# A two-layer mixed decoder step on one core: first gain rows transposed on their own, convolution and output projection reordered

### What is the reference?

```python
def swiglu_ffn(h, w_in, w_out):
    gate, up = jnp.split(h @ w_in, 2, axis=-1)
    return (jax.nn.silu(gate) * up) @ w_out

def conformer_conv(h, prev, w_pw1, b_pw1, w_dw, b_dw, ln_g, ln_b, w_pw2, b_pw2):
    a, g = jnp.split(h @ w_pw1 + b_pw1, 2, axis=-1)
    u = a * jax.nn.sigmoid(g)
    u_ext = jnp.concatenate([prev.astype(u.dtype), u], axis=1)
    c = lax.conv_general_dilated(u_ext, w_dw[:, None, :], ...) + b_dw      # 31 taps, one channel each
    c = jax.nn.silu(layernorm(c, ln_g, ln_b))
    return c @ w_pw2 + b_pw2, u_ext[:, -(CONV_WIDTH - 1):]

for li in range(DEPTH):                                                    # 2 layers
    x = x + 0.5 * swiglu_ffn(rmsnorm(x, norms[li, 0]), ffn_w_in[li, 0], ffn_w_out[li, 0])
    h = rmsnorm(x, norms[li, 1])
    if li < N_A_LAYERS:
        y, st = conformer_conv(h, ...)
    else:
        q = (h @ attn_w_q[lb]).reshape(B, T, N_GROUPS, HEADS_PER_GROUP, HEAD_DIM)
        ...                                # three groups of dilated attention, merged by softmax of their lse
        y = merge_groups(outs, lses).reshape(B, T, ATTN_WIDTH) @ attn_w_o[lb]
    x = x + y
    x = x + 0.5 * swiglu_ffn(rmsnorm(x, norms[li, 2]), ffn_w_in[li, 1], ffn_w_out[li, 1])
```

### What does the change do?

At the start, the six norm rows get a semaphore and a transposition of their own, ahead of the input's; the other parameters are transposed behind the first products of the first unit. The first unit's weights are split in the order A1, SA, A2, SB in place of SA, SB, A1, A2, between the terms.

In the convolution block, half of the DMAs that write uV go to GpSimd's queue; VectorE's taps are spread anew over the tiles (4 between the two chunks of a tile, then 3 or 12 behind its gated input, in place of 5 and 5); four of the mean's sums move; the matmuls of the attention bias tables move behind the variance sums and use split fp32r operands, which GpSimd prepares; pw2's output tile 1 runs three steps behind tile 0.

The output projection runs in token halves: the first half's high and low parts are made, and its first two tiles computed, before the second half's; four pairs of banks take turns in place of two; terms lag the residuals by a step or two on ScalarE and VectorE.

```diff
@@ -603,7 +623,7 @@
                 sp.wait_ge(S["st_ready"], KD)
             if n >= 2:
                 sp.wait_ge(S["conv_mm"], n - 1)
-            for g in range(4):
+            for g in range(2):
                 for q in range(NQ):
                     sp.dma_start(uV[32 * q:32 * q + 32, n % 2, g, :], ucat[32 * g:32 * g + 32, ct, q:q + VW]
                                  ).then_inc(S[f"uv_in{n % 2}"], 16)
@@ -824,20 +844,40 @@
         for n in range(CP):
             taps(n)
 
+            pool.wait_ge(S["u_ready"], CD + n + 1)
+            if n == 0:
+                pool.wait_ge(S["st_ready"], KD)
+            for g in range(2, 4):
+                for q in range(NQ):
+                    pool.dma_start(uV[32 * q:32 * q + 32, n % 2, g, :],
+                                   ucat[32 * g:32 * g + 32, CD + n, q:q + VW]).then_inc(S[f"uv_gp{n % 2}"], 16)
+
...
         me.mark(nc.gpsimd.memset(relE[32:33, :], NEG))
         me.wait()
-        me.mark(nc.gpsimd.memset(sel[:], 0.0))
+        me.mark(nc.gpsimd.memset(sel[:].bitcast(f32), 0.0))
...
+        nc.gpsimd.tensor_copy(relEh[:], relE[:])
+        nc.gpsimd.tensor_copy(E1r[:], E1[:])
+        nc.gpsimd.tensor_copy(E2r[:], E2[:])
+        nc.gpsimd.tensor_copy(Ebadr[:], Ebad[:])
+        nc.gpsimd.tensor_copy(selmh[:], selm[:])
+        me.mark(nc.gpsimd.tensor_copy(relqh[:], relq[:]))
+        me.wait()
+        nc.gpsimd.tensor_tensor(relEl[:], relE[:], relEh[:].bitcast(f32), ALU.subtract)
+        me.mark(nc.gpsimd.tensor_tensor(relql[:], relq[:], relqh[:].bitcast(f32), ALU.subtract))
+        me.wait()
...
+                for x, rel in enumerate((relqh, relql)):
+                    dst = sel[q, x, tg, :, :].rearrange("p g (j x) -> p g j x", j=PAIRS)[:, :, :, t:t + NT + 1:NT]
+                    src = rel[q, :].rearrange("p (g j x) -> p g j x", g=3, j=PAIRS)
+                    nx = nc.gpsimd.tensor_copy(dst.rearrange("p g j x -> p (g j) x"),
+                                               src.rearrange("p g j x -> p (g j) x").bitcast(f32))
         nx.then_inc(S["sel_ready"], 1)
...
-        act.dma_start(parR[NORM:NORM + 6, :], I["norms"].rearrange("a b n -> (a b) n")).then_inc(S["par_in"], 16)
+        act.dma_start(parR[NORM:NORM + 6, :], I["norms"].rearrange("a b n -> (a b) n")).then_inc(S["norms_in"], 16)
+        act.dma_start(parR[W_DW:NPAR, :], I["conv_w_dw"][0]).then_inc(S["par_in"], 16)
...
                       ).then_inc(S["par_in"], 16)
         for row, name in ((B_DW, "conv_b_dw"), (LN_G, "conv_ln_g"), (LN_B, "conv_ln_b"), (B_PW2, "conv_b_pw2")):
             act.dma_start(parR[row:row + 1, :], I[name]).then_inc(S["par_in"], 16)
-        act.dma_start(parR[W_DW:NPAR, :], I["conv_w_dw"][0]).then_inc(S["par_in"], 16)
...
-        for k in range(4):
+        def x_tile(k):
             act.wait_ge(S["x_t"], k + 1)
             nc.scalar.copy(tokens(xT, k)[:, 0:SEQ], ps[:, X_BANK[k], :]).then_inc(S["xa_copied"], 1)
-        act.wait_ge(S["par_ready"], 1)
+
+        x_tile(0)
+        x_tile(1)
+        act.wait_ge(S["gain_ready"], 1)
         terms_high(0)
+        x_tile(2)
+        x_tile(3)
+        splits_high(0)
+        units_start(0, 0, ("A1",))
+        terms_high(1)
         units_start(0, 0, ("SA",))
-        terms_high(1)
-        splits_high(0)
-        units_start(0, 0, ("SB",))
-        token_sums(0)
         splits_high(1)
-        units_start(0, 0, ("A1", "A2"))
+        units_start(0, 0, ("A2", "SB"))
         terms_high(2)
-        token_sums(1, 2)
+        token_sums(0, 1)
         splits_high(2)
         terms_high(3)
-        token_sums(3, 4)
+        token_sums(2, 3)
         splits_high(3)
+        token_sums(4)
         feed_forward(0)
...
         conv_out(CP - 1)
-        act.wait_ge(S["b_mm"], 1)
-        for n in range(3):
-            a, b = n * 512, min(R_LEN, (n + 1) * 512)
-            nc.scalar.mul(Rsb[:, a:b], ps[0:24, 4 + n, 0:b - a], -1.0).then_inc(S["b_ev"], 1)
         for k in range(KD):
             act.wait_ge(S["cc_ready"], k + 1)
             if k >= 2:
@@ -1155,6 +1197,10 @@
         act.wait_ge(S["var_mm"], KD)
         nc.scalar.activation(rstd[:], pair(0), ACT.Sqrt, scale=1.0 / D, bias=eps[:, 0:1]
                              ).then_inc(S["lnstd_ready"], 1)
+        act.wait_ge(S["b_mm"], 1)
+        for n, (a, b) in enumerate(R_PIECE):
+            c = n * 512
+            nc.scalar.mul(Rsb[:, c:b], ps[0:24, 4 + n, c - a:b - a], -1.0).then_inc(S["b_ev"], 1)
...
         act.wait_ge(S["pv_mm"], UNITS - 1)
-        for c in range(2):
-            split_high(CB["wo"] + c, c, SIZE["wo"])
+        split_high(CB["wo"], 0, SIZE["wo"])
+        act.wait_ge(S["o_evac"], UNITS - 1)
+        for k in range(PAIRS):
+            nc.scalar.copy(oH[:, k, 0], oT[:, k, 0]).then_inc(S["h_h"], 1)
         act.wait_ge(S["t_dve"], TURN["o", NB - 1][2])
         act.wait_ge(S["o_evac"], UNITS)
         for k in range(PAIRS):
-            nc.scalar.copy(oH[:, k], oT[:, k]).then_inc(S["h_h"], 1)
-        units_start(3, 0, ("SA", "SB"))
-
-        for m in range(KD):
-            if m % 2 == 0:
-                c = m // 2 + 2
-                split_high(CB["wo"] + c, c % 4, SIZE["wo"] if c < 4 else NEXT_SIZE["wo"])
-            p, k = divmod(m, 2)
-            term_high(3, p, k)
-            square("ffn3_in", m)
-            for x in ((1,), (2, 3))[k]:
-                term_split_high(3, p, x)
-            if m == 4:
+            nc.scalar.copy(oH[:, k, 1], oT[:, k, 1]).then_inc(S["h_h"], 1)
+        split_high(CB["wo"] + 1, 1, SIZE["wo"])
+
+        for m in range(KD + 1):
+            if m < KD:
+                if m % 2:
+                    c = m // 2 + 2
+                    split_high(CB["wo"] + c, c % 4, SIZE["wo"] if c < 4 else NEXT_SIZE["wo"])
+                term_high(3, *divmod(m, 2))
+                square("ffn3_in", m)
+            if m:
+                p, k = divmod(m - 1, 2)
+                for x in ((1,), (2, 3))[k]:
+                    term_split_high(3, p, x)
+            if m == 0:
+                units_start(3, 0, ("SA", "SB"))
+            elif m == 6:
                 act.wait_ge(S["w_ready"], CB["wo"] + CHUNKS["wo"])
                 units_start(3, 0, ("A1", "A2"))
         feed_forward(3)
...
         nc.vector.memset(eps[:], EPS).then_inc(S["consts_ready"], 1)
-        dve.wait_ge(S["par_t"], 1)
-        nc.vector.tensor_copy(par[:], ps[:, 7, 0:KD * NPAR].rearrange("p (k n) -> p k n", k=KD)
-                              ).then_inc(S["par_ready"], 1)
+        dve.wait_ge(S["gain_t"], 1)
+        nc.vector.tensor_copy(par[:, :, NORM:NORM + 6], ps[:, 7, 0:KD * 6].rearrange("p (k n) -> p k n", k=KD)
...
+            sample_part(g)
+
         sample_part(0)
+        sums_of(0)
         sample_part(1)
-        for k in range(4, KD):
-            dve.wait_ge(S["x_t"], k + 1)
-            nc.vector.tensor_copy(tokens(xT, k)[:, 0:SEQ], ps[:, X_BANK[k], :])
-            if k % 2:
-                sample_part(k // 2)
+        x_tiles(2)
+        splits_low(0)
+        x_tiles(3)
+        units_start(0, 0, ("A1",))
         units_sums(0, 0)
-        sums_of(0)
+        sums_of(1)
         units_start(0, 0, ("SA",))
-        sums_of(1)
-        splits_low(0)
-        units_start(0, 0, ("SB",))
         splits_low(1)
-        units_start(0, 0, ("A1", "A2"))
+        units_start(0, 0, ("A2", "SB"))
         for p in (2, 3):
             sums_of(p)
             splits_low(p)
+        dve.wait_ge(S["par_t"], 1)
+        nc.vector.tensor_copy(par[:, :, NORM + 6:], ps[:, 4, 0:KD * NPAR].rearrange("p (k n) -> p k n", k=KD)
+                              [:, :, NORM + 6:]).then_inc(S["par_ready"], 1)
         feed_forward(0)
...
                     state(ct)
-                if ct:
-                    taps(5)
+                if ct and v == 0:
+                    taps(4)
             dve.wait_ge(S["evac"], MB["pw1"] + 2 * ct + 6)
             dve.wait_ge(S["glu_done"], ct + 1)
 
@@ -1655,6 +1721,8 @@
             nc.vector.scalar_tensor_tensor(
                 us[:, ct, :, 30:30 + NT], a[:, SEQ:TOK].rearrange("p (b t) -> p b t", b=NB), w,
                 g[:, SEQ:TOK].rearrange("p (b t) -> p b t", b=NB), ALU.add, ALU.mult).then_inc(S["u_ready"], 1)
+            if 0 < ct < KD - 1:
+                taps(3 if ct <= CD else 12)
 
         dve.wait_ge(S["u_ready"], KD)
...
 
+        def half_low(k, t):
+
+            dve.wait_ge(S["h_h"], HB["wo"] + PAIRS * t + k + 1)
+            nc.vector.tensor_tensor(oL[:, k, t], oT[:, k, t], oH[:, k, t].bitcast(f32), ALU.subtract
+                                    ).then_inc(S["h_ready"], 1)
...
                 bias_low(s)
                 if sample_unit(s) is not None and sample_unit(s) + 1 < NB:
                     queries(sample_unit(s) + 1)
+            if s == UNITS + 2:
+                split_low(CB["wo"], 0, SIZE["wo"])
             if 0 <= s - 3:
                 values_out(s - 3)
+            if s == UNITS + 2:
+                for k in range(PAIRS):
```

(244 more changed lines are left out.)

6 lines of the change are left out of this document (2 added, 4 removed).

### What does the profiler show before the change?

One profiled execution on the slowest core, in us unless ns is written; L12 is line 12 of the kernel. 1 busy time (PEld: TensorE's weight loads), 2 busy tenths in 40 slices (PEclk: granted clock), 3 DMA queues, 4 the chain that ended last, 5 costly groups with the idle time before them and its releaser, 6 DMA issues.

```text
span 2358.4 us, 41158 instructions
## 1 busy us (share of the span) xinstructions
PE 2260.8 (96%) x17394; PEld 2132.1 (90%) x17394; DVE 1646.8 (70%) x2166; ACT 891.7 (38%) x1157; POOL 132.9 (6%) x146
## 2 busy tenths in 40 slices
PE   5999999979899999999999999999999979999998
PEld 5999999966499999998778999999977769999998
DVE  6983994677779948963347965984446668956973
ACT  6441443211455413433224432443145545423433
POOL 0000001200110000001000000001011110000001
PEclk8999999989899999999999999999999999999999
DMA  4543442543335435532437543532759723323321
GB/s 133 160 150 107 155 150 80 170 113 96 80 103 161 143 101 165 158 92 63 131 120 235 193 133 95 166 120 75 215 161 286 225 72 98 88 84 97 90 86 53
DMA packets 372761, 306.63 MB, mean 130 GB/s; under 512 B 13831, under 2 KB 337423, under 8 KB 371723
## 3 DMA queue, kind: packets, MB, share of 16 engines
q1 hardware_dynamic: 367391, 237.29, 35.5%
q0 software_dynamic: 5184, 67.43, 8.0%
q10 hardware_dynamic: 60, 0.18, 0.0%
HBM read 285.51 MB, written 70.54 MB: 151 GB/s over the span
## 4 chain that ended last, share of the span: by engine, by line
PE 87%; DVE 7%; issue 2%; ACT 2%; DMA 1%; SPq 0%; ACTq 0%; POOL 0%; DVEq 0%
PE ps L1874 31%; PE ps L1930 13%; PE ps L1932 13%; PE ps L1931 13%; PE ps L2251 2%; PE ps L2253 2%; PE ps L2252 2%; PE ps L2130 1%; PE ps L2296 1%; PE ps L2368 1%; PE ps L2344 1%; PE ps L2379 1%; DVE cT L1629 1%; PE ps L2331 1%; PE ps L2314 1%
## 5 line engine op out<-in xcount | busy, mean ns | idle before, releaser
L988 ACT CAST hlS<-blk 128x1024 fp32r<-128x1024 f32 x176 | 184.7, 1053 | 220.5 <-PE ps L1932 176.8
L1874 PE MATMUL ps<-actH,oWA 128*128 128x288 f32 x1408 | 250.4, 296 | 0.0
L1874 PE MATMUL ps<-actH,oWB 128*128 128x288 f32 x1408 | 250.1, 296 | 0.0
L1530 DVE SCALAR_TENSOR_TENSOR cs<-ps,rstd 128x576 f32<-128x576 f32 x64 | 48.5, 758 | 246.8 <-PE ps L1874 246.8
L1372 DVE TENSOR_TENSOR hlS<-blk,hlS 128x1024 fp32r<-128x1024 f32 x176 | 213.7, 1217 | 3.0 <-ACT hlS L988 3.0
L1930 PE MATMUL ps<-tM,hlA 128*128 128x288 f32 x704 | 212.4, 302 | 0.2
L1874 PEld LDWEIGHTS ps<-actH,oWA 128*128 128x128 f32 x1408 | 209.0, 189 | 1.2 <-DVE cs L1434 0.7
L1930 PE MATMUL ps<-tM,hlS 128*128 128x288 f32 x704 | 208.3, 296 | 1.8 <-DVE xT L1343 1.8
L1874 PEld LDWEIGHTS ps<-actH,oWB 128*128 128x128 f32 x1408 | 208.8, 189 | 0.0
L1930 PE MATMUL ps<-tE,hlS 128*128 128x288 f32 x704 | 208.5, 296 | 0.0
L1931 PE MATMUL ps<-tM,hlA 128*128 128x288 f32 x704 | 208.2, 296 | 0.0
(11 more groups left out here) (277 smaller groups left out, 5496.4 us busy)
## 6 DMA issues: line engine op xcount, KB each, us to landing
blk<-in_ffn_w_in SPq DMA_DIRECT2D x352, 256.0 KB, 4.0
raws<-in_ffn_w_out SPq DMA_DIRECT2D x64, 704.0 KB, 4.6
out_kv_sample<-in_cache_kv_w POOLq DMA_DIRECT2D x8, 4064.0 KB, 15.6
out_kv_sample<-in_cache_kv_w POOLq DMA_DIRECT2D x8, 2016.0 KB, 9.3
wst<-in_conv_w_pw SPq DMA_DIRECT2D x24, 512.0 KB, 4.5
wst<-in_w_kv SPq DMA_DIRECT2D x24, 512.0 KB, 3.9
kc<-in_cache_kv_w SPq DMA_DIRECT2D x40, 256.0 KB, 8.1
uV<-ucat SPq DMA_DIRECT2D x80, 105.5 KB, 2.2
```

The costliest lines, as they stand in the source:

```text
L988: nc.scalar.copy(o, a).then_inc(S["f_h"], 1)
L1530: nc.vector.scalar_tensor_tensor(px[m % 2], pair(2 + m % 2), 0.5, rstd[:], ALU.mult, ALU.mult).then_inc(S["px_ready"], 1)
L1874: nx = nc.tensor.matmul(outs[t], a, b[:, t, :], start=start and first, stop=stop and b is xh and not first)
```

### How fast was the old version?

| | before |
|---|---|
| median of 3 runs | 2359.22 us (2358.57 to 2360.2) |
| the profiled execution | 2360.65 us, span 2358.4 us |
| mean granted TensorE clock | 0.983 |
| PE busy | 2260.8 us, 96% |
| DVE busy | 1646.8 us, 70% |
| ACT busy | 891.7 us, 38% |
| POOL busy | 132.9 us, 6% |
| chain that ended last | PE 87%, DVE 7%, issue 2%, ACT 2%, DMA 1% |

### Did it help?

Change in run time: -1.3%.

The changed kernel took 2330.24 us (median of 4 runs, 2325.2 to 2331.25) against 2359.6 us before (2358.57 to 2360.2): a ratio of 0.9869, 95% interval 0.9855 to 0.9882, or 29.4 us less. The forecast was 2322 us, with a range of 2308 to 2337.

A forecast was written before the change was run, and what follows sets the result against it. TensorE was taken to bound the kernel nearly everywhere, waiting in three stretches for VectorE, a transfer or splits. Terms 8 + 24 + 7 = 39 us, less 2, gave 37 us, or 2322 us, range 2308 to 2337.

The forecast's parts named there:

- The case that was feared: Strongest way to slower: GpSimd's issues and bias-table conversions delay each convolution 5 us and the layer norm 10; 2366 us, slower 0.03.
- The convolution block, forecast at 24 us: Convolution block: less waiting for uV, shorter tail, bias matmuls off the chain, interleaved pw2; together 27 us, taken as 24.
- some ten us: Before the first convolution: with fewer taps in that stretch, the gated input comes some ten us sooner.
- 15 us until the last tile: Convolutions: earlier gated input and half the issues elsewhere save about 15 us, including TensorE's lower clock behind the long wait.
- 3 for the tail: Convolution block's tail: 20 taps left in place of 23, at about a microsecond each, give 3 us.
- 6 for the bias tables: Ahead of the variance sums: bias matmuls of 2.68 and 3.34 us leave the chain, giving 6 us.
- 3 for pw2: End of the convolution block: the interleaved pw2 tiles give 3 us.
- less 3: Convolution block: its sum of 27 us is taken as 24, for taps that now press on the later chunks.
- The output projection, forecast at 7 us: Output projection: earlier start of the first half (3 us) and terms out of the residual's way (4 us) give 7 us.
- The start, forecast at 8 us: Start: norm rows alone and A1 first let the first product start earlier; VectorE's splits and sums still limit; 8 us.
- ten or more us earlier: Start: the first product, which waits 14.2 us for A1, starts ten or more us earlier.
- The 2 us taken off for waits that come back: Behind the three stages: 2 us of wait comes back, taking the sum from 39 to 37 us.

### Why the forecast came near, and which term was wrong

**The main cause.** Most of the 29.4 us comes from the convolution block: with its part of the change alone the kernel took 2337.44 us, 22.9 us less than before. There, VectorE worked on its own taps before it made the gated input from which TensorE's convolutions are fed. The copies uV of that input came late, and TensorE waited 22.0 us for them in three convolutions, 6.1 us after the change. That the order of VectorE's work is the main reason, and not the issuing of the copies from two engines, is shown by undoing each alone: with the taps back in their old places and the copies still issued by two engines, the kernel took 2343.42 us, 13.2 us more than the changed one; with the copies all on one engine and the taps in the new places it took 2330.43 us, 0.2 us more. Both undone cost 22.4 us (2352.68 us), so the second queue does help, by 9.3 us, but only where the input is late. The case that was feared, slow issues and conversions on GpSimd that hold up the convolutions and the layer norm, did not come: its issues took 498 ns each, and the layer norm's root came 25.5 us earlier.

**The convolution block, forecast at 24 us: right in size, not in its parts.** The block alone measured 22.9 us. The mechanism was VectorE's lag, busy 57.4 of 63 us before the first convolution, and the first copy was issued 11.2 us sooner (499.0 to 487.8 us), as forecast ("some ten us"). The first convolution, at 10.02 us for its wide matmuls behind the long wait before, takes 7.07 us after it, with the granted clock no longer lowered; the forecast had this in. Of the block's terms, 15 us until the last tile, 3 for the tail, 6 for the bias tables and 3 for pw2, less 3, the traces show these:
- Until the last tile, forecast at 15 us: the fourth convolution starts 18.4 us earlier (580.40 to 562.01 us), 1.1 us of which the kernel had when the block began.
- The tail gained 1.4 us by the last mean sums (19.8 us earlier) where 3 us were forecast. Between the gated input's last tile and the mean, TensorE still waits 4.4 us for uV and then 3.1 us for VectorE's last taps. The last convolution's wide matmuls take 9.97 us.
- Taking the bias tables out of the way, forecast at 6 us, shifts the chain by 5.8 us in the two profiles: the last mean sums end 19.8 us earlier (at 596.42, from 616.26) and the variance sums start 25.6 us earlier (623.55 to 597.97). That is a difference of kernels in which the tables' matmuls also became cheaper; putting only the order back cost 1.5 us by the medians (2331.78 us), not clear of the spread.
- The interleaved first two tiles of pw2, forecast at 3 us, bring at most about 2 us: ScalarE's first square root for the layer norm is 25.5 us earlier and its third split of pw2's weights 27.6 us (664.29 to 636.64). At the output matmuls of the next feed-forward the lead is 26.5 us.

The terms were added, and that is where this part of the forecast was wrong. With the taps in their old places and all copies on one engine, but the bias tables, the mean's sums and the pw2 tiles changed, the kernel was 7.7 us ahead of the one before, and the start and the output projection are worth 7.2 us of that. So the bias tables and the pw2 tiles, 9 us of the forecast, and the moved sums together gave about 0.5 us there, which is not clear of the noise. TensorE waited 5.0 us for VectorE's last taps instead, a wait that the kernel before did not have. The block's gain hangs on the taps and the copies (22.4 us with both undone, where the forecast had 15 and 3), and the rest can pay only once VectorE is no longer late; of it, only the order of the bias tables was undone with the taps in their new places (the 1.5 us). That a sum of separate terms came near 22.9 us, though the terms are not separate, is partly luck.

**The output projection, forecast at 7 us: right in size.** Two kernels that differ by it alone lie 6.6 us apart (2337.44 and 2330.8 us). The waits for the second half's low parts (3.6 us) and for the residuals (8.0 us) are gone, and a wait of 9.6 us for the next feed-forward's weight splits stands in their place. TensorE's waits from the end of attention to that feed-forward's first units, before and after:

```profile
PE ps L1874 <- DVE xT L1343: 8.0, 4, 3.3
PE ps L1874 <- DVE oL L1325: 3.6, 1, 3.6
```

```profile
PE ps L2010 <- DVE hlA L1432: 10.4, 2, 9.6
PE ps L2528 <- DVE wHL L1371: 2.6, 1, 2.6
```

The listed waits hardly shrink in sum (11.6 us before, 13.0 us after), so they alone are not the gain. In the two kernels that differ by this part alone, the stretch from attention's last matmul to the last feed-forward's output matmuls takes 176.1 and 169.3 us. TensorE is busy for 159.62 and 155.35 us of it with 1133 matmuls in both, so 4.3 of the 6.8 us are matmuls that run faster: behind a wait they start 0.24 us apart, later 0.13 us, and before the change such waits came more often. No run isolates this.

TensorE is now held mostly by VectorE's work, 31.0 of 34 us busy. The chain there begins with a transfer of the next feed-forward's weights, 4.75 us from 1877.45 us, and then runs almost only through VectorE until 1916.4 us; these two bound what a further reordering could give.

**The start, forecast at 8 us: this term was wrong.** Putting the start back cost 0.6 us (2330.8 against 2330.24 us), within the spread of the runs. The first copy of uV is issued 0.9 us later then (488.7 against 487.8 us), which fits. The step that failed was the size taken from a first product that starts "ten or more us earlier". It does start 12.3 us earlier (24.43 in place of 36.75 us), but the products behind it depend on splits and sums that VectorE makes one after another. These are rows of VectorE's timeline before and after (start us, us, line, operation, and in brackets an idle time ahead of it); the last one of each is the start of the weight sums for the second unit:

```profile
22.96 0.28 DVE L1562 COPY xT<-ps 128x128 f32<-128x128 f32 x1
23.15 1.22 DVE L1395 TENSOR_TENSOR blk<-blk 128x1024 f32<-128x1024 f32 x1
...
47.92 1.20 DVE L1395 TENSOR_TENSOR blk<-blk 128x1024 f32<-128x1024 f32 x1
```

```profile
18.13 0.69 DVE L1636 COPY xT<-ps 128x512 f32<-128x512 f32 x1 [3.65 <-PE ps L2180]
...
24.09 1.22 DVE L1455 TENSOR_TENSOR blk<-blk 128x1024 f32<-128x1024 f32 x1
...
45.35 1.20 DVE L1455 TENSOR_TENSOR blk<-blk 128x1024 f32<-128x1024 f32 x1
```

Before the change VectorE idled until the parameters came, at 18.4 us. After it, it can do only the first terms early and then waits until 18.1 us, because the second half of the input lands at 17.0 us, when the parameters also landed before. So the parameter rows hid a transfer that ended at nearly the same time. From there the work is the same, and it reaches the second unit 2.6 us earlier (45.35 in place of 47.92). Of this, 1.3 us are lost again before the convolution block, where the new wait for the parameters holds back the square root's table load until TensorE's square sum is done. The Trainium skill, in "ScalarE: Activation LUTs", section "What ACT_TABLE_LOAD costs", puts the load at about 1283 ns; the trace agrees with 1.28 us. The page adds a drain, for 2.66 us in all; here the root starts 1.30 us behind the load's start, so no drain shows.

**The 2 us taken off for waits that come back** did not show as a stage of their own. By the medians the parts are 22.9, 6.6 and 0.6 us, together 30.1 us, against 29.4 us measured. They are steps of one series of kernels, so this sum is no test: it differs from 29.4 us only by the two medians of the kernel before. The forecast's 37 us missed by 7.6 us, and the start's term alone missed by 7.4.

**Open.** Why one of four executions of the changed kernel took 5 us less than the rest is not settled. In that execution the last transfer into kvs took 6.67 us, where the kernels of the experiments showed 6.93 to 8.05 us and the kernel before 9.63 us, and TensorE waited 0.7 us for the first keys, where they showed 1.4 to 3.7 us; both are transfers that the change does not touch, and together they could make up part of it. Another part may lie in the convolution block. From the square root ahead of it to the next feed-forward's output matmuls that execution took 364.1 us, and two kernels with the same code for the block took 365.8 and 368.7 us. The longest had its first convolution's wide matmuls at 8.77 us in place of 7.07, and its variance sums at 9.91 us in place of 8.42, both behind waits.

### What carries over to other kernels?

When an engine has its own share of a stage and also feeds another engine, it should make the feed first and fill with its own work behind it; a faster transfer bought nothing measurable here once the feed was early. Savings in one stage are not to be added: while one engine is late, what another engine is spared turns into waiting. A first instruction that starts earlier is worth only as much as the last of the work behind it moves, so the gain of a new start is read at the first point that both kernels must reach, here VectorE's sums for the second unit. Before counting a wait as saved, look for a transfer that ends at nearly the same time behind it.

### What did the runs show of the hardware?

- Sharing 16 issues between SyncE and GpSimd shortened the time to issue them, not to move them: for the first tile SyncE's queue took 10.1 us for 16 and 6.2 us for 8, beside GpSimd's 8 in 4.0 us (medians of 598 and 498 ns each), while the median from issue to landing grew, as the two views of uV's DMAs show, first from one queue (the kernel with all copies on SyncE) and then from two (the changed kernel):

```profile
DMA to landing us min/median/max: 2.1/2.2/3.6
```

```profile
DMA to landing us min/median/max: 2.3/3.7/5.6
```

  The Trainium skill says in "DMA: Bandwidth & Descriptors", section "Issuing engines are not separate DMA queues", that starting DMAs from several engines saves only the issuing time, since they run on the same 16 DMA engines. The trace agrees with 2.2 and 3.7 us.
- The length of a wait alone did not decide what the matmuls behind it took. The convolutions' 64 wide matmuls took 7.07 us behind waits of 1.76 us (the changed kernel) and 1.93 us (the third convolution before), but 8.77 us behind 1.96 us (with the start put back), 8.77 and 9.97 us behind waits of 4.4 us, and 10.02 us behind 10.8 us. The granted clock over them is 1.00 where they take 7.07 us, 0.81 at 8.77 us and 0.71 at 9.97 us, which are mixtures of the 1.2 and 2.4 GHz levels.
- VectorE's taps slowed down beside GpSimd's builds of the diagonal weights dW. The two instructions of a tap take 0.75 and 0.28 us alone. Before the change GpSimd made two builds in a row (from 457.81 us, 3.89 us in all), and VectorE's instructions in that stretch were these:

```profile
457.96 1.94 DVE L1630 SCALAR_TENSOR_TENSOR cT<-ucat,par,cT 128x64 f32<-128x64 f32 x1
459.94 2.30 DVE L1629 SCALAR_TENSOR_TENSOR cT<-ucat,par,cT 128x512 f32<-128x512 f32 x1
```

  In the changed kernel one build falls there (from 455.38 us) and one tap instruction takes 1.94 us; the next build, from 492.02 us, meets one of 2.23 us. All eight profiled kernels show it.
- A wait placed ahead of a function of another table moves the table's load behind it: 1.30 us of exposed time for a wait that was itself long over (the parameters were copied at 43.9 us, the load ran at 434.4 us).
